# Narrow weight regions cut into pieces of four, eight or sixteen row blocks in place of two

**Profile.** How to read it: one execution, slowest core, us unless ns; L and a number is a source line. 1 busy time by engine, 2 the same in 40 slices (tenths; PEclk the granted TensorE clock), 3 DMA queues, 4 the chain that set the end, 5 groups by cost and what they waited for, 6 DMA issues and landing times.

```text
span 3669.0 us, 42148 instructions
## 1 busy us (share of the span) xinstructions
PE 3505.8 (96%) x16561; PEld 2749.0 (75%) x16561; DVE 1603.2 (44%) x2679; ACT 1349.7 (37%) x2091; POOL 490.2 (13%) x741
## 2 busy tenths in 40 slices
PE   7899999999989999999989999999899999988996
PEld 6687887888867777888857786788677877766885
DVE  7885554434344444433252535542423233255432
ACT  4343443433233333422242436532324323255422
POOL 0001212322110100101100000121000101010211
PEclk9999999999999999999999979999999999999998
DMA  5775333455347865544324333453334544332631
GB/s 166 228 227 182 121 104 118 146 162 194 115 143 209 220 184 149 189 145 139 117 101 122 100 111 100 132 191 120 109 94 119 182 136 127 115 104 92 210 129 69
DMA packets 281637, 525.08 MB, mean 143 GB/s; under 512 B 64765, under 2 KB 102212, under 8 KB 276320
## 3 DMA queue, kind: packets, MB, share of 16 engines
q1 hardware_dynamic: 224992, 336.60, 30.9%
q0 software_dynamic: 54272, 182.52, 14.6%
q10 hardware_dynamic: 2176, 3.28, 0.3%
HBM read 408.32 MB, written 113.97 MB: 142 GB/s over the span
## 4 chain that ended last, share of the span: by engine, by line
PE 86%; DVE 6%; ACT 4%; issue 2%; DMA 1%; POOL 1%; SPq 0%; ACTq 0%; DVEq 0%; POOLq 0%
PE pg L471 75%; PE pm L1168 2%; PE pm L1197 2%; PE pm L1184 1%; PE pm L2209 1%; ACT whi L364 1%; PE pm L901 1%; PE pm L2212 1%; DVE xa_n L571 1%; DVE xb_n L571 1%; POOL acc L520 1%; DVE b_lo L566 0%; DVE a_lo L566 0%; PE pm L539 0%; PE pm L2197 0%
## 5 line engine op out<-in xcount | busy, mean ns | idle before, releaser
L370 DVE TENSOR_TENSOR wlo<-raw,whi 128x1024 fp32r<-128x1024 f32 (+4 forms) x553 | 663.6, 1205 | 1470.1 <-ACT whi L364 1469.5
L364 ACT ACTIVATE whi<-raw 128x1024 fp32r<-128x1024 f32 (+4 forms) x553 | 554.0, 1008 | 1198.3 <-PE pg L471 1188.7
L471 PE MATMUL pg<-a_hi,whi 128*128 128x512 f32 x1856 | 757.8, 408 | 16.9 <-DVE a_lo L566 8.1
L471 PE MATMUL pg<-a_lo,whi 128*128 128x512 f32 x1856 | 742.1, 400 | 0.0
L471 PE MATMUL pg<-a_hi,wlo 128*128 128x512 f32 x1856 | 741.5, 400 | 0.0
L471 PE MATMUL pg<-b_hi,whi 128*128 128x512 f32 x1552 | 623.4, 402 | 13.5 <-DVE wlo L370 8.4
L471 PE MATMUL pg<-b_lo,whi 128*128 128x512 f32 x1552 | 615.6, 397 | 0.0
L471 PE MATMUL pg<-b_hi,wlo 128*128 128x512 f32 x1552 | 615.3, 396 | 0.0
L471 PEld LDWEIGHTS pg<-a_hi,whi 128*128 128x128 f32 x1856 | 352.4, 190 | 111.2 <-issue 21.5
L471 PEld LDWEIGHTS pg<-a_hi,wlo 128*128 128x128 f32 x1856 | 351.2, 189 | 89.0 <-issue 1.3
L471 PEld LDWEIGHTS pg<-a_lo,whi 128*128 128x128 f32 x1856 | 352.0, 190 | 83.1 <-issue 2.5
(11 more groups left out here) (404 smaller groups left out, 3864.0 us busy)
## 6 DMA issues: line engine op xcount, KB each, us to landing
raw<-in_l_w_in SPq DMA_DIRECT2D x160, 512.0 KB, 3.7
raw<-in_ab_w_in SPq DMA_DIRECT2D x112, 512.0 KB, 3.7
zt<-stage POOLq DMA_DIRECT2D x141, 256.0 KB, 3.6
raw<-in_c_w_in SPq DMA_DIRECT2D x64, 512.0 KB, 4.6
raw<-in_l_w_out SPq DMA_DIRECT2D x64, 512.0 KB, 4.1
raw<-in_ab_w_out SPq DMA_DIRECT2D x32, 512.0 KB, 3.8
raw<-in_glu_w SPq DMA_DIRECT2D x32, 512.0 KB, 4.2
raw<-in_c_w_out SPq DMA_DIRECT2D x32, 512.0 KB, 3.6
```

The source lines that it names most:

```text
L364: nc.scalar.activation(used(whi, n), used(raw, n), ACT.Copy).then_inc(hi_ready, 1)
L370: nc.vector.tensor_tensor(used(wlo, n), used(raw, n), used(whi, n).bitcast(F32), ALU.subtract).then_inc(lo_ready, 1)
L471: ins = nc.tensor.matmul(pg[m][:r.rows(m), :r.cols()], lhsT, rhs, start=(kt == 0 and n_pass == 0), stop=(kt == r.kts - 1 and n_pass == 2))
```

**Old kernel.**

- time, median of 3 runs: 3670.39 us (3668.46 to 3671.49)
- profiled execution, its own time: 3670.8 us
- its span in the trace: 3669.0 us
- TensorE matmuls busy: 3505.8 us, 96% of the span
- TensorE weight loads busy: 2749.0 us, 75%
- VectorE busy: 1603.2 us, 44%
- ScalarE busy: 1349.7 us, 37%
- product line L471 on the chain that ended last: 75%
- splits `whi` (L364) and `wlo` (L370): 553 each, 554.0 and 663.6 us busy
- mean granted TensorE clock: 0.973

**Computes.**

```python
# first block, layer 0: GLA and forgetting attention
AB_SIZES = (512, 512, 1024, 16, 1024, 1024, 1024, 1024, 8, 1024)   # q k v lr gate | q k v f gate
g_q, g_k, g_v, g_lr, g_gate, f_q, f_k, f_v, f_f, f_gate = jnp.split(h @ w_in, split_idx, axis=-1)
log_a = jax.nn.log_sigmoid((g_lr @ alpha_up + alpha_b)) / GLA_TAU
...
# first block, layer 1: S5 state space, GLU, w_out
# second block, layer 0: LRU with a convolution, sliding window attention
EVEN_SPLITS = [1024, 1024, 1024, 128, 128, 1024]       # lru x, gate | q, k, v, gate
# second block, layer 1: MLA and differential attention
ODD_SPLITS = [768, 512, 64, 1024, 1024, 1024, 1024, 1024]   # cq, ckv, kr, gate | dq, dk, dv, dgate
```

**Change tried.** A region of 2048 rows and few columns holds more row blocks in one piece, as many as fill a slot of 1024 columns: 4 for 256 columns, 8 for 128, 16 for 64 and for 24. The pitch between the row blocks in a slot shrinks from 512 columns to 1024 divided by their number. The matmuls and the bytes stay the same; the pieces fall from 8 to 4 (256 columns), 2 (128) and 1 (64 or 24), which makes 523 pieces of 553. The first product phase has 41 pieces in place of 48, the sliding window's 20 in place of 32, the latent one 21 in place of 32 (its narrow regions have 5 in place of 16).

```diff
@@ class Region
-        self.pieces = kts // PK
+        self.pk = min(kts, PK * BLK // width) if kts == KT else PK
+        self.pitch = PK * BLK // self.pk
+        self.pieces = kts // self.pk
@@ window
-    def window(w):
-        return lambda i, q, c0: w[q * PK * P:(q + 1) * PK * P, bass.ds(c0 + i * BLK, BLK)].rearrange(
+    def window(w, width=BLK):
+        pk = min(KT, PK * BLK // width)
+        return lambda i, q, c0: w[q * pk * P:(q + 1) * pk * P, bass.ds(c0 + i * BLK, BLK)].rearrange(
             "(k p) n -> p k n", p=P)
@@ load_piece
-            sp.dma_start(raw[:, slot, :].rearrange("p (k n) -> p k n", k=PK)[:, :, :r.width],
+            sp.dma_start(raw[:, slot, :].rearrange("p (k n) -> p k n", k=r.pk)[:, :, :r.width],
                          src[:, :, :r.width]).then_inc(raw_in[slot], 16)
@@ used
-        w = used_columns[n]
-        return ring[:, n % RING, :] if w == BLK else ring[:, n % RING, :].rearrange("p (k c) -> p k c", k=PK)[:, :, :w]
+        w, pk = used_columns[n]
+        whole = ring[:, n % RING, :]
+        return whole if w * pk == PK * BLK else whole.rearrange("p (k c) -> p k c", k=pk)[:, :, :w]
@@ pe_piece
-            for k in range(PK):
-                kt = q * PK + k
+            for k in range(r.pk):
+                kt = q * r.pk + k
...
-                    c = k * BLK
+                    c = k * r.pitch
```

More of the change, by code:

```diff
@@ L237, in T @@
             lo = n // BLK * BLK
-            made.append(Region(window(w), KT, c0 + lo, 1, n % BLK, "T", evac, to_zt(dst, at + lo)))
+            made.append(Region(window(w, n % BLK), KT, c0 + lo, 1, n % BLK, "T", evac, to_zt(dst, at + lo)))
         return made
     def beside_in_one(w, parts, evac, dst):
-        r = Region(window(w), KT, parts[0][0], 1, sum(n for _, n in parts), "T", evac, to_zt(dst))
+        width = sum(n for _, n in parts)
+        r = Region(window(w, width), KT, parts[0][0], 1, width, "T", evac, to_zt(dst))
         r.joined, at = [], 0
@@ L251, in N @@
     def N(w, c0, n, dst, at=0):
-        return [Region(window(w), KT, c0, max(n // BLK, 1), min(n, BLK), "N", "copy", to_zn(dst, at))]
+        return [Region(window(w, min(n, BLK)), KT, c0, max(n // BLK, 1), min(n, BLK), "N", "copy", to_zn(dst, at))]
     def resid(w):
@@ L284, in build @@
         ("A", [Region(window(w1), KT, L1["cq"], 1, BLK, "T", "keep", None, 0, 0),
-               Region(window(w1), KT, L1["cq"] + BLK, 1, MQR - BLK, "T", "keep", None, 0, 4),
+               Region(window(w1, MQR - BLK), KT, L1["cq"] + BLK, 1, MQR - BLK, "T", "keep", None, 0, 4),
                Region(window(w1), KT, L1["ckv"], 1, BLK, "T", "keep", None, 0, 6)]
@@ L336, in load_piece @@
             for at, width, c0 in r.joined:
-                sp.dma_start(raw[:, slot, :].rearrange("p (k n) -> p k n", k=PK)[:, :, at:at + width],
+                sp.dma_start(raw[:, slot, :].rearrange("p (k n) -> p k n", k=r.pk)[:, :, at:at + width],
                              r.w(i, q, c0)[:, :, :width]).then_inc(raw_in[slot], 16)
@@ L349, in sp_piece @@
             load_piece(sp, r.piece0 + i * r.pieces + q + LOAD_AHEAD)
-    used_columns = [r.width for _, rs in PHASES for r in rs for _ in range(r.blocks * r.pieces)]
+    used_columns = [(r.width, r.pk) for _, rs in PHASES for r in rs for _ in range(r.blocks * r.pieces)]
     def used(ring, n):
-        w = used_columns[n]
-        return ring[:, n % RING, :] if w == BLK else ring[:, n % RING, :].rearrange("p (k c) -> p k c", k=PK)[:, :, :w]
+        w, pk = used_columns[n]
+        whole = ring[:, n % RING, :]
+        return whole if w * pk == PK * BLK else whole.rearrange("p (k c) -> p k c", k=pk)[:, :, :w]
     def split_hi(act, n):
```

**After the run.** Faster: a run takes 1.2% less time than it did.

The changed kernel takes 3624.23 us (median of 4 runs, 3623.44 to 3627.55) against 3670.94 us (4 runs, 3668.46 to 3673.05): 46.7 us less, a ratio of 0.9875 with a 95% interval of 0.9858 to 0.9892. It is 1.3% faster, and by over twice what was forecast.

What follows compares the result with a forecast made beforehand. The prediction took TensorE to bound the kernel and summed 8 + 7 + 1 + 2 = 18 us of savings to 3652 us, 8 in 10 between 3637 and 3666.

Steps and rivals of the forecast that it cites:

- balance and not from less work: Whole kernel: matmuls and their sizes stay, one full split replaces eight small ones; only the balance of side steps moves.
- The term for the clock: v's 180 matmuls in the sliding window's projection: the low clock was expected to stay with them, so only 1 us back.
- the full clock was a rival: v's matmuls in the sliding window's projection: keeping the full clock would save up to 19 us more; chance 1 in 5.
- The first phase: First product phase, 24-column pieces: table steps go beside wide pieces, returning 8 us of TensorE's 13.9 us idle time.
- The stretch ahead of v: Sliding window's projection, narrow k pieces: LRU steps spread evenly return about 7 us of TensorE's 8.6 us idle time.
- The latent phase: Latent phase: TensorE's wait of 2.1 us behind 256-column pieces should go, counted as 2 us.
- The premise that a narrow piece lasts a quarter of a wide one or less: All narrow regions: a piece lasts about a quarter of a wide one or less, yet brings as many half pieces.
- The slower side: VectorE, about 90% packed in the first phase, delays wide splits and LRU steps stall: some 10 us added; slower 0.06.

**Why the prediction was wrong in size and right in direction.**

The main cause of the measured 46.7 us is that the kernel's side work is spaced by the count of pieces, and that narrow pieces, short but counted in full, gathered side steps beside almost no matmuls. TensorE ran dry there, and its clock fell. Of the 47.4 us by which the traced span is shorter, 16.3 are idle time of TensorE and 31.1 are the same matmuls being shorter. With the old small pieces kept and the steps alone spaced by weight, the kernel took 3633.0 us for 3669.49, 36.5 of the 46.7 us.

- That the gain would come from balance and not from less work was right. The changed kernel has the same 16561 matmuls, and VectorE and ScalarE, which are not the bottleneck, are busy for 4.6 and 6.0 us less.
- The forecast added 8 + 7 + 1 + 2 to 18 us. Its three terms of idle time, 8, 7 and 2, come near the measured 16.3 in sum, but by luck: they gave 11.6, 4.0 and 0.5. The term for the clock was 1 us, and that is where the sum failed.
- The clock of v's matmuls (v is the 128 value columns of the sliding window) was the step that failed, and the largest one. The forecast counted 1 us for it, holding that matmuls of 128 columns bring the low clock with them, since they had run at 0.50 for 38 us without idling; the full clock was a rival with 1 chance in 5. In fact they kept whichever clock they met. Entered with a gap of only 0.8 us, all 192 ran at 1.00, 0.106 us each in place of 0.211, and the stretch of 288 matmuls with them took 44.07 us for 65.91, a gain of 21.8 us; the forecast had priced this rival at up to 19. An 8.2 us wait put ahead of v in the changed kernel took the clock to 0.50 for all of v and the kernel to 3650.97 us; v cut into small pieces again, without such a wait, kept it at 1.00 and took 3626.88. So the clock at which v is met decides, and idle time close ahead of v lowers it; the length of the pieces made no difference. A gap need not reach v: in the run with small pieces and even spacing 3.6 us of idle time lowered the clock too, but 18 matmuls of 512 columns came between, and v ran at 1.00. In the trace before, the two explanations looked alike: there was one sample, behind a 5.4 us wait and only six matmuls of 512 columns.
- This is the clock gate that the Trainium skill, "TensorE: Matmul & The Clock Gate", section "What's actually happening", describes: a gate sets TensorE's rate by how busy the engine has been, with 1.2 and 2.4 GHz as its two levels. The trace agrees on the levels, by 0.211 and 0.106 us a matmul at 0.50 and 1.00. For v in the kernel before the measurement differs from that description, if it is read so that an engine without idle time comes to the upper level: 180 matmuls ran for 38 us without idle time, and the clock stayed at 0.50.
- The first phase was sized at 8 us and gave 16.9. The step was to hold back nearly half of the 13.9 us of idle time beside the 24 columns, because VectorE would be at about 90%. Over the phase 11.6 us of idle time went: TensorE is busy for 33.73 of the same 34 us, where it was busy for 20.14, and some 2 us of idle time come back later in short waits. VectorE was at up to 38.11 of 41 us there, and TensorE waited for its table steps 3.9 us in all, 0.7 at most. The forecast also took all 13.9 us for waits for VectorE's table steps; 5.1 of them were waits for the load of an S5 input, which went as well. The other 5.3 us are matmuls that became shorter, a term that the forecast did not have: the clock in those 34 us was 0.85 before and is 1.00 after. With this region alone changed the kernel took 3651.82 us, 17.7 less.
- The stretch ahead of v was sized at 7 us and gave 4.9, 4.0 of idle time and 0.9 of shorter matmuls. The 5.4 us wait for a split went, but the LRU's waits for its own chain did not shrink (8.7 before, 9.6 after), and the waits for ScalarE to empty a PSUM bank grew from 0.8 to 1.3.
- The latent phase was sized at 2 us, for a 2.1 us wait said to stand behind 256-column pieces. It stood ahead of the fourth wide piece of the phase, before any narrow one, and is still there, 2.3 us. By the chain's landmarks the kernel gains 1.0 us from the gates' products to the end of this phase, 0.5 of it idle time.
- The premise that a narrow piece lasts a quarter of a wide one or less does not hold for v: its pieces had 24 matmuls of 128 columns, 2.5 us at the full clock and 5.1 at the half one, for 5.6 us of a wide piece.
- The slower side, a packed VectorE that holds up wide pieces' splits, did not come: the only wait for a split in the first phase is as long as before, 4.4 us for 4.3, and the LRU's chain costs 0.9 us more.
- What the larger pieces give apart from the spacing is a longer lookahead of the splits: with small pieces and even spacing one 3.6 us wait for a split stayed in k, and that stage was 5.6 us longer. The other 3 to 4 us by which that run is slower are not explained.

**What to carry to other kernels.**

Where other work is put between pieces, space it by the pieces' time, not by their number: one stretch of short pieces is enough to starve the bounding engine in a stage that has room on the whole. And price an idle gap of TensorE by what comes behind it: 3.6 us of idle time ahead of 18 matmuls of 512 columns cost these 1.8 us more than at the full clock, 8.2 us ahead of 192 matmuls of 128 columns cost 20.7 more. When a trace shows matmuls only at the low clock, look at what stood ahead of them before taking that clock as theirs.

**What the runs showed of the hardware.**

TensorE's clock is not a function of the matmuls in flight alone. The same back-to-back matmuls of 128x128 weights by 128 columns ran for all of their 192 at 0.50 when met at 0.50, and at 1.00 when met at 1.00. Matmuls of 512 columns raised it again: in the run with the wait put back from 0.50 to 0.82 and on to 1.00 in the 10 us after v, and in the run with small pieces and even spacing it rose within 18 of them, 6.03 us, after a 3.6 us wait. Six of them, after a 5.4 us wait in the kernel before, ran at 0.50 throughout. The length of the gap and the number of these matmuls were not varied apart.

The narrow matmuls are also dear by the column. At the full clock one of 128 columns takes 0.106 us from start to start (47 in 5 us) and one of 512 columns 0.233 (24 in 5.60 us), 45% of the time for a quarter of the columns.
